# Gate rows of the last two expert pairs: gathered by DMA instead of formed on VectorE, and the row load moved to the end

### What is the reference?

```python
hid = silu(einsum('td,edf->tef', t, we_g)) * einsum('td,edf->tef', t, we_u)
routed = einsum('tef,efd->td', hid * combine[..., None], we_d)
x = x + g2 * (routed + shared)      # g2: one row for context, one for latent
y = rmsnorm(x, final_norm_g)
```

### Which lines change?

The g2 rows are no longer loaded at pair 6 into `Fm`. SyncE loads them into `U`, together with the parked tile of `x`, after the last pair's gate and up weights and ahead of its down weights. The slot gates of the last two pairs are gathered by GpSimd's queue straight from the stored rows in DRAM: VectorE only computes a 0/1 index for each slot. The last pair's gather waits for that pair's gate and up weights, the one before waits for the matmuls of pair 29. The load of the final norm's gain no longer waits for the last down weights. On VectorE, one `gate_sum` and one `add_sum` move from ahead of the last pair's hidden product to behind it.

```diff
-        g2_rows = rows_of(Fm, 0)
+        g2_rows = rows_of(U, 0)
...
+                if p == PAIRS - 1:
+                    src = mod_rows[MOD_AT["g2"], :, :].rearrange("c n -> (c n)").rearrange("(o n) -> o n", o=1).broadcast_to([P, 2 * D])
+                    sp.wait_ge(sem("g2_stored"), 16)
+                    sp.dma_start(g2_rows.rearrange("p c n -> p (c n)"), src).then_inc(sem("g2_rows_in"), 16)
+                    sp.dma_start(x[:, 0, :], x0_rows).then_inc(sem("x0_back"), 16)
                 pair_freed(sp, PARTS * p + 2)
                 for n in range(2):
                     load_down(sp, e[n] * P, p, n, f"down_in{p % 3}")
-                if p == PAIRS - 1:
-                    sp.dma_start(x[:, 0, :], x0_rows).then_inc(sem("x0_back"), 16)
...
+            def gather_gates(p):
+
+                if p == LAST - 2:
+                    pool.wait_ge(sem("gate_up_done"), p)
+                else:
+                    pool.wait_ge(sem(f"gate_up_in{p % 3}"), 64 * (p // 3 + 1))
+                pool.wait_ge(sem("scattered"), 6 * (SHARED_FROM + 12))
+                pool.wait_ge(sem("slot_kinds"), p - (LAST - 3))
+                stand_alone(pool, "passed")
+                n = KEEP + 1 + p % 2
+                pool.indirect_dma_start(slot_gate[p], None, mod_rows[MOD_AT["g2"], :, :], bass.IndirectOffsetOnAxis(idx[:, n:n + 1], 0),
+                                        bounds_check=1, oob_is_err=False).then_inc(sem("gates_in"), 16)
...
-                if p == THIRD_AT + 2:
-                    pool.wait_ge(sem("third_done"), 1)
-                    load_rows("g2", g2_rows)
-            pool.wait_ge(sem(f"down_in{(LAST - 1) % 3}"), 32 * ((LAST - 1) // 3 + 1))
+                if p in slot_gate:
+                    gather_gates(p)
             pool.wait_ge(sem("y_gated"), 2)
             pool.dma_start(fin_g, A["final_norm_g"].rearrange("(o n) -> o n", o=1).broadcast_to([P, D])).then_inc(sem("fin_in"), 16)
...
+                if isinstance(p, int) and p in slot_gate:
+                    n = KEEP + 1 + p % 2
+                    v.tensor_scalar(idx[:, n:n + 1], idx_f[:, k:k + 1], float(CTX - T), None, ALU.is_ge).then_inc(sem("slot_kinds"), 1)
+                    dve.wait_ge(sem("slot_kinds"), p - (LAST - 3))
...
-                v.tensor_scalar(slot_gate[p], g2_rows[:, 0, :], slot_kinds[:, j, 0:1], None, ALU.mult).then_inc(sem("gate_formed"), 1)
-                dve.wait_ge(sem("gate_formed"), 2 * j + 1)
-                v.scalar_tensor_tensor(slot_gate[p], g2_rows[:, 1, :], slot_kinds[:, j, 1:2], slot_gate[p], ALU.mult, ALU.add).then_inc(sem("gate_formed"), 1)
...
-                dve.wait_ge(sem("gate_formed"), 2 * (j + 1))
+                dve.wait_ge(sem("gates_in"), 16 * (j + 1))
...
                 if last:
                     gate_sum(0, 1)
-                    gate_sum(1, 2)
-                    add_sum(0, 1)
...
                 if last:
+                    add_sum(0, 1)
+                    gate_sum(1, 2)
+                    gate_sum(2, 0)
                     add_sum(1, 2)
-                    gate_sum(2, 0)
                     add_sum(2, 0)
```

More of the change, by code:

```diff
@@ L256, in trunk_kernel @@
         cbf = sb("cbf", [P, 2, P], BF16)
-        idx = sb("idx", [P, KEEP + 1], I32)
+        idx = sb("idx", [P, KEEP + 3], I32)
         idx_f = sb("idx_f", [P, KEEP + 1])
@@ L395, in trunk_kernel @@
         ssq_low = small[:, 307:310]
-        slot_kinds = small[:, 310:314].rearrange("p (j c) -> p j c", c=2)
         R = DTf.rearrange("p (n c e) -> p n c e", n=8, c=TT)
@@ L2433, in _ @@
                     remainder(p)
-                if n in slot_gate:
-                    gates_of_slots(n)
             def base():
```

### What did one profiled run look like?

One profiled execution on the slowest core, in us unless ns is written; L12 is line 12 of the kernel. 1 busy time (PEld: TensorE's weight loads), 2 busy tenths in 40 slices (PEclk: granted clock), 3 DMA queues, 4 the chain that ended last, 5 costly groups with the idle time before them and its releaser, 6 DMA issues.

```text
span 891.7 us, 11428 instructions
## 1 busy us (share of the span) xinstructions
PE 870.0 (98%) x4186; PEld 446.7 (50%) x4186; DVE 476.2 (53%) x1037; ACT 166.8 (19%) x349; POOL 56.9 (6%) x74
## 2 busy tenths in 40 slices
PE   7999999999999999999999999999999999989995
PEld 6874445876655546644544444444444344433432
DVE  3635398935886955534344443544434454434667
ACT  4222012010000034121211211112111121211213
POOL 1020100100000000200010000000000000000000
PEclk9999999999999999999999999999999999999998
DMA  8998333602575857399999999999999999999982
GB/s 320 389 376 224 124 124 130 224 20 111 201 284 193 349 236 259 121 402 417 422 419 419 421 419 420 419 418 417 418 421 418 421 420 419 420 396 401 413 345 103
DMA packets 65642, 286.95 MB, mean 322 GB/s; under 512 B 6696, under 2 KB 6752, under 8 KB 42544
## 3 DMA queue, kind: packets, MB, share of 16 engines
q1 hardware_dynamic: 58336, 264.56, 75.0%
q0 software_dynamic: 7248, 21.63, 6.5%
HBM read 286.30 MB, written 4.33 MB: 326 GB/s over the span
## 4 chain that ended last, share of the span: by engine, by line
PE 92%; DMA 4%; DVE 2%; issue 1%; ACT 1%; SPq 0%; DVEq 0%; ACTq 0%
PE bank L1283 24%; PE bank L1308 12%; PE bank L842 12%; PE bank L1326 9%; PE bank L835 9%; PE bank L1059 5%; DMA ring<-in_w_exp_up 3%; PE bank L1220 2%; PE bank L1106 1%; PE bank L1223 1%; PE bank L847 1%; PE bank L852 1%; PE bank L1324 1%; PE bank L1294 1%; PE bank L1014 1%; PE bank L1012 1%
## 5 line engine op out<-in xcount | busy, mean ns | idle before, releaser
L1283 PE MATMUL bank<-ring,QK 128*64 128x512 f32 (+1 forms) x1056 | 228.3, 598 | 3.1 <-DMA ring<-in_w_exp_up 2.5
L2308 DVE TENSOR_TENSOR hT<-bank,hT 128x512 f32<-128x512 f32 x174 | 109.7, 684 | 83.4 <-PE bank L1326 82.5
L1283 PEld LDWEIGHTS bank<-ring,QK 128*64 128x64 f32 (+1 forms) x1056 | 70.7, 129 | 125.7 <-issue 125.7
L2297 DVE SCALAR_TENSOR_TENSOR VG<-VG,cw,bank 128x256 f32<-128x256 f32 x32 | 15.4, 481 | 165.4 <-issue 159.1
L1308 PE MATMUL bank<-ring,VG 128*64 128x512 f32 (+1 forms) x512 | 102.3, 598 | 0.4 <-ACT VG L1682 0.4
L842 PE MATMUL bank<-hT,ring 128*128 128x384 f32 x256 | 86.0, 489 | 0.0
L835 PE MATMUL bank<-ring,hT 128*128 128x512 f32 x192 | 82.7, 593 | 0.0
L1326 PE MATMUL bank<-y_hi,slotT 128*128 128x512 f32 x180 | 80.9, 449 | 0.0
L1326 PE MATMUL bank<-y_lo,slotT 128*128 128x512 f32 x180 | 70.9, 394 | 0.0
L1689 ACT CAST y_hi<-bank 128x512 fp32r<-128x512 f32 x60 | 32.3, 589 | 195.2 <-PE bank L1326 191.9
L842 PEld LDWEIGHTS bank<-hT,ring 128*128 128x128 f32 x256 | 47.8, 190 | 33.7 <-issue 2.4
(11 more groups left out here) (428 smaller groups left out, 955.2 us busy)
## 6 DMA issues: line engine op xcount, KB each, us to landing
ring<-in_w_exp_down SPq DMA_DIRECT2D x56, 1024.0 KB, 18.4
ring<-in_w_exp_gate SPq DMA_DIRECT2D x48, 1024.0 KB, 14.1
ring<-in_w_exp_up SPq DMA_DIRECT2D x48, 1024.0 KB, 17.3
ring<-in_w_ada SPq DMA_DIRECT2D x12, 2048.0 KB, 12.4
ring<-in_w_in SPq DMA_DIRECT2D x9, 2048.0 KB, 17.7
spare<-in_w_exp_gate SPq DMA_DIRECT2D x8, 1024.0 KB, 13.6
spare<-in_w_exp_up SPq DMA_DIRECT2D x8, 1024.0 KB, 16.9
spare<-in_w_exp_down SPq DMA_DIRECT2D x8, 1024.0 KB, 21.3
```

What stands on the lines that cost most here:

```text
L1283: ins = mm(ps[0][rows, :], xT[:, k, rows], gate_up_of(p, n)[:, k, :, :], start=(k == 0), stop=(k == KC - 1))
L2308: v.tensor_tensor(into, o, into, ALU.add).then_inc(sem("summed"), 1)
```

### What were the times without the change?

| what | value |
|---|---|
| median of three runs | 891.22 us |
| the profiled execution, its span | 893.57 us, 891.7 us |
| TensorE busy | 870.0 us, 98% |
| VectorE busy | 476.2 us, 53% |
| ScalarE busy | 166.8 us, 19% |
| DMA, mean over the span | 322 GB/s |
| DMA in most slices of the second half | 417 to 422 GB/s |
| granted TensorE clock | 0.993 |

### What did the forecast say?

TensorE was taken to bound the expert stretch, evenly matched with full DMA engines. 2.5 us gained early against 6.3 us late, or VectorE's order if slower, gave +1 to +2 us: 892.4 us expected, range 888.3 to 896.5.

### Faster or slower?

Run time went up by 0.51%.

The changed kernel took 895.99 us, the median of six runs (893.41 to 897.19), against 891.25 us before (six runs, 888.93 to 893.57): a ratio of 1.0051, 95% interval 1.003 to 1.0073. It is slower by 4.7 us.

A forecast was written before the change was run, and what follows sets the result against it.

The forecast's parts named there:

- The early gain: Pair 6: 1.05 MB of gate rows leave the full queue, later weights land up to 2.5 us sooner, two waits nearly vanish.
- The late bytes: Ahead of the last pair's down weights: 2.62 MB, 6.3 us; weights land near 875.0, about 1.1 us after the old start.
- the rival: Last pair: late last gather and full engines make first gate product and down weights slip, about 896.5 us; slower 0.16.
- VectorE's order: Last pair: two more 1.22 us operations behind the hidden product put the gated product at 877.9 instead of 876.02 us.
- The gathers' latency: Last pair: the last gather starts only when gate/up weights are in, takes 8.6 us to land, delaying the first gate product.

### Why was the prediction wrong about no change, and right that DMA bytes decide?

The main cause is the bytes that the change puts ahead of the last pair's down weights: the parked x tile, the final norm's gain and two gathers of slot gates, 0.52 MB each. They share the DMA engines with those weights, and TensorE waits for the weights (3.62 us in the profiled execution, none before). With the x tile and the gain put back behind the weights the kernel took 891.08 us, 1.0003 of the time before; with constants in place of the gathers 892.67 us (1.0021); with both 889.46 us (0.9988). So the ratio goes from 1.0051 to 0.9988, 0.63 points or 5.6 us, when these 2.1 MB are gone. The other way round, the kernel before with the x tile and the gain put ahead of the weights was 1.1 us slower (1.0012).

**The early gain: right.** The prediction let the waits near pair 26 nearly vanish once 1.05 MB of gate rows no longer sat in a full queue. In the profiled executions the way from pair 0 to the last pair took 489.6 us before and 485.0 us after. With the rows put back at pair 6 TensorE waited 2.5 us for gate/up weights again. With only the rows late, constants as slot gates and the new order on VectorE, the kernel is 1.4 us faster than before. So the late rows look like a gain if nothing else goes in front of the last weights; a kernel that differs from the one before in the rows alone was not run.

**The late bytes: right in kind, set against a start that was late itself.** The failing step is "the down weights land near 875.0, about 1.1 us after the old start". The old start is the 873.97 us at which TensorE used these weights in the trace before, 2.7 us after they had landed. But in that trace TensorE had lost some 4.6 us on the way to the last pair, and the execution was the slowest of its six (893.57 us against a median of 891.25). Where TensorE loses less on the way, it is ready sooner, little of those 2.7 us is to spare, and the same landing costs more than 1.1 us.

The landing itself came sooner than the step had it. Counted from the start of pair 0, the weights landed at 497.1 us before and TensorE could start on them at 499.3 after: 2.2 us later, not 3.8, although the step left the final gain (0.52 MB, at most 1.25 us at 418 GB/s) to the rival. The prediction read the engines as full until 870 us. The windows of the trace before (us, then busy time and instructions of each engine, granted TensorE clock, DMA share and GB/s) show them full until 862 us only, so there was room behind that point:

```profile
858.00:862.00 4.00, 4.00 (x33) 1.51 (x36) 2.33 (x4) 0.00 (x0) 0.00 (x0) 1.00 1.02 412
862.00:866.00 4.00, 4.00 (x36) 1.41 (x32) 2.50 (x5) 0.67 (x2) 0.00 (x0) 1.00 0.70 282
866.00:870.00 4.00, 4.00 (x44) 1.24 (x40) 3.96 (x7) 0.55 (x1) 0.00 (x0) 1.00 0.31 128
```

Then TensorE came out of 3.62 us of idleness at half clock, and the last down matmuls took 4.91 instead of 3.64 us: 1.3 us that no term of the sum held. From the last pair's gate/up matmuls to the end the profiled execution lost 5.6 us (33.5 instead of 27.9), and it gained 4.6 us before: 1.0 us more from pair 0 on, close to the forecast's 1.2 us. That is luck: the landing was reckoned 1.6 us too late, and the clock was put at nothing.

The timed runs lost 4.7 us, most likely because their kernel before had less to gain on the way than the trace. In three other kernels whose rows are loaded at pair 6 the way from pair 0 to the last pair took 486.4 to 487.7 us, with late rows 484.6 to 485.2 in four. An estimate from these: 1.2 to 3.1 us gained early and 5.6 us lost late leave 2.5 to 4.4 us, if the last pair of the kernel before always takes as long as in its one trace. The changed kernel's profiled execution was also quicker than its timed runs, so what its slower executions add was not seen.

With the gate rows back at pair 6 and the rest as changed the kernel took 893.27 us (1.0038). Its trace has no wait before the last down matmuls, but 2.5 us of waits for gate/up weights and a gate product 1.35 us late behind VectorE's sums. There the loss takes other paths, and its split is open.

On the shared engines the Trainium skill, "DMA: Bandwidth & Descriptors", section "Queues, rings and completion order", says that each DMA engine takes turns between the queues that have work for it, packet by packet. The traces agree with such sharing: the final gain, issued on GpSimd's queue beside the last weights, landed 9.3 us later, and 4.4 us later when it was issued behind them. They do not show the order of the packets.

**VectorE's order: right as the next limit, not as the cause.** Two more VectorE operations stand behind the last hidden product. The prediction put the gate product behind them at about 877.9 us, and took the slower of that and the weights. It had the weights as the quicker, at about 877; in the trace they were the slower: the sums ended at 871.8 us, 3.5 us before the product. Where the weights are in time, with only the gate rows late, the product does follow the sums, at 871.46 us, 3.1 us behind the start of the down matmuls instead of 2.05 as in the kernel before. Putting the old order back with the rows early moved the time from 1.0038 to 1.0036 of before; the intervals reach about 0.15 points (1.3 us) to either side, so a cost of 1.3 us could be neither shown nor excluded.

**The gathers' latency: not the cause.** The prediction's rival for a slower end had the last gather of slot gates arrive late. It landed 8.3 us after its issue at 862.37 us, about 870.7 us, before the down matmuls began at 871.99. Leaving the gathers out gained 2.7 us, no more than 1.05 MB at 418 GB/s and the slow matmuls account for.

**The chances.** The forecast gave 0.74 to a change within 0.5% and 0.16 to slower. The change is slower by 0.51%, clear of noise, with an interval on both sides of 0.5%. The time lies inside the range of 888.3 to 896.5 us, at its upper end, which stood for the rival: there the late bytes and the earlier final gain share the engines and the down weights slip, which came about. The last hidden product slips there too; in the trace it waited 0.39 us, for ScalarE.

### What carries over to other kernels?

Before moving a load to the end, list every byte that is to land ahead of the last operand on all queues together; the rate of the full engines is a first price (2.5 us for 1.05 MB here, where the gathers cost 2.7 and the x tile with the gain 4.3). A load that nobody needs yet (a gain, a parked tile) belongs behind that operand. One trace can be the slowest of its kernel, and the spare time read from it then misleads: compare it with the timed runs, and test the parts alone. A wait on TensorE can cost more than its length, through the clock behind it.

### What did the runs show of the hardware that was not expected?

The clock. After the 3.62 us wait the granted clock was 0.50, the 1.2 GHz level, from 872 to 874 us, and 32 matmuls took 4.91 us (769 ns each instead of 595). In the kernel before, a wait of 2.54 us was followed by a mean of 0.79 from 784 to 792 us and 8.78 us instead of 7.09. After waits of 2.71 and 1.68 us in two experiments it stayed at 1.00 and the matmuls took 3.64 us. So waits of nearly the same length did and did not cost the clock. The Trainium skill, "TensorE: Matmul & The Clock Gate", Part 1, says that the gate goes by how busy the engine has been of late, at half or full rate; the 0.50 and 1.00 of these rows agree.

The DMA's end. Around TensorE's wait (868.4 to 872.0 us) the engines were not full: their mean busy share was 0.57 from 866 to 870 us and 0.25 from 870 to 872, at 232 and 102 GB/s. The last weights come in over a tail in which this share falls, in the kernel before too (0.70 and 0.31 from 862 to 870 us). So bytes ahead of them share a tail, and their size at 418 GB/s is only a rough price: 1.05 MB is 2.5 us by it, and cost 1.1, 2.7 and 4.3 us in three places.
